# Three RMS norms of a hybrid decoder step: GpSimd scales half of the tile groups, the variance runs ahead of other set-up work, the result's rows get twelve slots and six banks

**Trace summary.** How to read it: one execution, slowest core, us unless ns; L and a number is a source line. 1 busy time by engine, 2 the same in 40 slices (tenths; PEclk the granted TensorE clock), 3 DMA queues, 4 the chain that set the end, 5 groups by cost and what they waited for, 6 DMA issues and landing times. The chain is left out here.

```text
span 2192.0 us, 41319 instructions
## 1 busy us (share of the span) xinstructions
PE 2075.0 (95%) x15033; PEld 1942.6 (89%) x15033; DVE 1443.3 (66%) x2666; ACT 1003.0 (46%) x1516; POOL 280.7 (13%) x425
## 2 busy tenths in 40 slices
PE   5999999999999999999999799999999999989996
PEld 3898989898988998998999799898989889879996
DVE  7554756556557484686655567877788788775544
ACT  3444444434433443353343336556456565554432
POOL 1010201010102011020100011131221211200000
PEclk9999999999999999999999799999999999999998
DMA  5574848585848567495975466576675765756851
GB/s 148 147 261 126 294 148 290 162 275 169 269 117 261 172 197 253 128 318 184 322 232 166 120 195 187 166 211 185 195 211 161 216 185 179 216 196 193 283 173 63
DMA packets 337098, 437.01 MB, mean 199 GB/s; under 512 B 17624, under 2 KB 296664, under 8 KB 335532
## 3 DMA queue, kind: packets, MB, share of 16 engines
q1 hardware_dynamic: 298316, 297.67, 44.5%
q0 software_dynamic: 38448, 137.76, 18.6%
q10 hardware_dynamic: 224, 0.05, 0.0%
HBM read 355.35 MB, written 80.06 MB: 199 GB/s over the span
## 5 line engine op out<-in xcount | busy, mean ns | idle before, releaser
L145 PE MATMUL bank<-xn_hi,w_hi 128*128 128x288 f32 x3584 | 1084.0, 302 | 24.9 <-issue 9.4
L146 PE MATMUL bank<-xn_lo,w_hi 128*128 128x288 f32 x3584 | 1065.2, 297 | 4.6 <-issue 4.6
L147 PE MATMUL bank<-xn_hi,w_lo 128*128 128x288 f32 x3584 | 1062.5, 296 | 0.0
L132 DVE TENSOR_TENSOR w_lo<-w_raw,w_hi 128x1024 fp32r<-128x1024 f32 x512 | 624.2, 1224 | 613.7 <-ACT w_hi L126 604.2
L126 ACT ACTIVATE w_hi<-w_raw 128x1024 fp32r<-128x1024 f32 x512 | 540.7, 1059 | 942.1 <-PE bank L147 842.6
L145 PEld LDWEIGHTS bank<-xn_hi,w_hi 128*128 128x128 f32 x3584 | 680.5, 190 | 51.8 <-issue 34.0
L147 PEld LDWEIGHTS bank<-xn_hi,w_lo 128*128 128x128 f32 x3584 | 682.2, 190 | 4.9 <-issue 4.9
L146 PEld LDWEIGHTS bank<-xn_lo,w_hi 128*128 128x128 f32 x3584 | 681.4, 190 | 5.6
L1268 DVE SCALAR_TENSOR_TENSOR state<-state,decay,bank 128x512 f32<-128x512 f32 x128 | 92.2, 741 | 0.0
L1894 POOL DMA_DIRECT2D out_ssm_s<-ssd_state x64 | 48.0, 756 | 309.6 <-DVE ssd_state L2327 246.5
L2164 ACT ACTIVATE ssd_state<-ssd_state,ssd_we 128x128 f32<-128x128 f32 x256 | 82.5, 413 | 0.0
(11 more groups left out here) (455 smaller groups left out, 2298.9 us busy)
## 6 DMA issues: line engine op xcount, KB each, us to landing
w_raw<-in_w_in_ab SPq DMA_DIRECT2D x224, 512.0 KB, 3.8
w_raw<-in_w_in_c SPq DMA_DIRECT2D x128, 512.0 KB, 4.1
w_raw<-in_w_out_ab SPq DMA_DIRECT2D x64, 512.0 KB, 4.5
w_raw<-in_w_out_c SPq DMA_DIRECT2D x64, 512.0 KB, 3.5
state<-in_state_gla POOLq DMA_DIRECT2D x32, 512.0 KB, 9.8
out_gla_s<-state POOLq DMA_DIRECT2D x32, 512.0 KB, 4.2
state<-in_state_mlstm_c POOLq DMA_DIRECT2D x32, 512.0 KB, 10.0
out_mc_s<-state POOLq DMA_DIRECT2D x32, 512.0 KB, 4.7
```

The source lines that it names most:

```text
L132: dve.tensor_tensor(core.w_lo[:, j], core.w_raw[:, j % RAW], core.w_hi[:, j].bitcast(F32), ALU.subtract).then_inc(ws["split"], 1)
L145: pe.matmul(banks[m][:, 0:T], core.w_hi[:, j, kk, col], hi[:, k], start=f, stop=False)
L146: pe.matmul(banks[m][:, 0:T], core.w_hi[:, j, kk, col], lo[:, k], start=False, stop=False)
L147: ins = pe.matmul(banks[m][:, 0:T], core.w_lo[:, j, kk, col], hi[:, k], start=False, stop=e)
```

**Old kernel.**

- Time, median of 3 runs (lowest, highest): 2191.18 us (2187.0, 2192.86)
- The profiled execution: its own time, and its span in the trace: 2193.48 us, 2192.0 us
- Busy share of TensorE, VectorE, ScalarE, GpSimd: 95%, 66%, 46%, 13%
- TensorE busy in 0 to 20, 20 to 40, 40 to 60 us (set-up): 13.72, 6.33, 12.06 us
- TensorE busy in 2160 to 2180 and 2180 to 2192 us (end): 7.79, 5.57 us
- Set-up: TensorE's total of the squares: starts at 22.20 us, 1.33 us for its two passes
- One group of four tiles: ScalarE's conversion, VectorE's subtraction: 1.16 us, 1.35 us
- One tile's scaling on VectorE, x16 in each norm: 0.51 us each, about 0.44 us apart
- Last store of the result issued: 2188.34 us

**Computes.**

```python
def _rms(x):
    return x * lax.rsqrt(jnp.mean(jnp.square(x), axis=-1, keepdims=True) + EPS)
def rmsnorm(x, w):
    return (_rms(x.astype(F32)) * w.astype(F32)).astype(x.dtype)
...
y, sg, sc, sn, sm, scv = ab_mixer(rmsnorm(x, p['norm_ab'][i]), ...)
x = x + y
y, ss, sv = c_mixer(rmsnorm(x, p['norm_c'][i]), ...)
x = x + y
return (rmsnorm(x, p['final_norm']), ...)
```

**Change tried.** In each norm VectorE now scales only groups 0 and 2, tile by tile. GpSimd scales groups 1 and 3 with multiplies over a whole group: by the weight as soon as the squares have been taken and the tile stored, and by the root once VectorE signals it. VectorE's subtractions come after both of its groups instead of between them. In set-up the variance is computed ahead of the masks and parameter copies, and at the join ahead of the gate's low part. In the output projection the sums of the squares stand ahead of the additions of the next two tiles. At the end the twelve blocks of rows have a slot each (four before) and go round six PSUM banks (three before).

```diff
@@ -191,6 +191,7 @@
         self.sq, self.var, self.r, self.tmp = sq, var, r, tmp
         self.ready, self.squared, self.scaled, self.high, self.var_ok, self.r0, self.done, self.sq_free, self.total = (
             sem(f"{tag}_{n}") for n in "x_ready squared scaled high variance r_first normed sq_free total".split())
+        self.root, self.weighted, self.pool_scaled = sem(f"{tag}_root"), sem(f"{tag}_weighted"), sem(f"{tag}_pool_scaled")
         self.stored = [sem(f"{tag}_x_stored{q}") for q in range(KT // 4)]
 
     def store(self, sp, dst, q):
@@ -224,29 +225,49 @@
             then()
         if self.y is None:
             for i in range(0, KT, 4):
-                act.wait_ge(self.scaled, i // 4 + 1)
+                act.wait_ge(self.pool_scaled if i % 8 else self.scaled, i // 8 + 1)
                 act.activation(self.core.xn_hi[:, i:i + 4], self.xT[:, i:i + 4], ACT.Copy).then_inc(self.high, 1)
 
-    def vector(self, dve, bank, steps):
+    def scale(self, eng, g, sem):
+
+        c = self.core
+        if self.y is None:
+            eng.wait_ge(self.stored[g], 16)
+        for k in range(4 * g, 4 * g + 4):
+            w = c.parT[:, self.wcol + k:self.wcol + k + 1]
+            x = self.xT[:, k]
+            ins = eng.scalar_tensor_tensor(x, x, w, self.r[:], ALU.mult, ALU.mult)
+        ins.then_inc(sem, 1)
+
+    def vector(self, dve, bank, steps, between=None):
         dve.wait_ge(self.total, 1)
         dve.tensor_scalar(self.var[:], bank[:, 0:T], 1.0 / D, EPS, ALU.mult, ALU.add).then_inc(self.var_ok, 1)
+        if between is not None:
+            between()
         dve.wait_ge(self.r0, 1)
         steps.then_wait(rsqrt_newton(dve, self.r[:], self.var[:], self.tmp[:], steps))
-        c = self.core
-        for k in range(KT):
-            if self.y is None and k % 4 == 0:
-                dve.wait_ge(self.stored[k // 4], 16)
-            w = c.parT[:, self.wcol + k:self.wcol + k + 1]
-            x = self.xT[:, k]
-            ins = dve.scalar_tensor_tensor(x, x, w, self.r[:], ALU.mult, ALU.mult)
-            if self.y is not None:
-                ins.then_inc(self.done, 1)
-            elif k % 4 == 3:
-                ins.then_inc(self.scaled, 1)
-            if self.y is None and k % 4 == 3 and k > 3:
-                self.rest(dve, k - 7)
+        dve.sem_inc(self.root, 1)
+        self.scale(dve, 0, self.scaled)
+        self.scale(dve, 2, self.scaled)
         if self.y is None:
-            self.rest(dve, KT - 4)
+            for g in range(4):
+                self.rest(dve, 4 * g)
+
+    def gpsimd(self, pool):
+
+        wide = lambda ap: ap.unsqueeze(2).broadcast_to([P, 4, T])
+        for g in (1, 3):
+            pool.wait_ge(self.squared, 4 * g + 4)
+            if self.y is None:
+                pool.wait_ge(self.stored[g], 16)
+            x = self.xT[:, 4 * g:4 * g + 4]
+            w = self.core.parT[:, self.wcol + 4 * g:self.wcol + 4 * g + 4]
+            pool.tensor_tensor(x, x, wide(w), ALU.mult).then_inc(self.weighted, 1)
+        pool.wait_ge(self.root, 1)
+        pool.wait_ge(self.weighted, 2)
+        for g in (1, 3):
+            x = self.xT[:, 4 * g:4 * g + 4]
+            pool.tensor_tensor(x, x, self.r[:].unsqueeze(1).broadcast_to([P, 4, T]), ALU.mult).then_inc(self.pool_scaled, 1)
 
     def rest(self, dve, k):
 
@@ -341,6 +362,8 @@
             wv = io["w_in_ab"][0].rearrange("(k p) c -> p k c", p=P)
             for c, src, n in ((0, 6144, 16), (32, 14352, 4), (64, 14356, 4)):
                 pool.dma_start(gw[0][:, :, c:c + n], wv[:, :, src:src + n]).then_inc(gw_in, 16)
+            pool.wait_ge(par_t, 5)
+            norm.gpsimd(pool)
 
         @block.vector
         def _(dve):
...
+            def masks_and_parameters():
+                dve.wait_ge(p_in, 16 * 7)
+                dve.wait_ge(p_in_pool, 16 * (len(plan) - 6))
+
+                dve.tensor_copy(par[96:128, 1].rearrange("p (two c) -> p two c", two=2),
+                                dsk[:].unsqueeze(2).broadcast_to([32, 2, 64])).then_inc(dex, 1)
...
+                dve.wait_ge(gw_hi, 1)
+                dve.tensor_tensor(gw[2][:], gw[0][:], gw[1][:].bitcast(F32), ALU.subtract).then_inc(gw_lo, 1)
+
+            norm.vector(dve, core.bank[4], st, masks_and_parameters)
             dve.sem_inc(ws["split"], RAW)
             split_lo(dve, core, ws, 0)
             dve.wait_ge(norm.done, KT // 4)
...
-        self.RS = 4
+        self.RS = 12
+        self.ring = [core.bank[i] for i in (5, 6, 7, 2, 3, 0)]
@@ -1478,6 +1505,7 @@
         if self.gw is not None:
             pool.dma_start(self.gw[:], self.io["w_in_c"][0].rearrange("(k p) c -> p k c", p=P)[:, :, 10240:10304]).then_inc(self.gw_in, 16)
             pool.wait_ge(self.gw_in, 16)
+        self.norm.gpsimd(pool)
 
     def t_group(self, pe, og, par):
         op = self.op
@@ -1505,23 +1533,21 @@
         if self.last:
 
             for f in range(4):
-                pe.wait_ge(norm.done, 4 * f + 4)
+                pe.wait_ge(norm.pool_scaled if f % 2 else norm.scaled, f // 2 + 1)
                 for j in range(3):
                     n = 3 * f + j
-                    if n >= 3:
-                        pe.wait_ge(self.y_rows[(n - 3) % 2], (n - 3) // 2 + 1)
+                    if n >= 6:
+                        pe.wait_ge(self.y_rows[n % 2], (n - 6) // 2 + 1)
                     for m in range(4):
                         w_ = P if j < 2 else TS
-                        i = pe.transpose(B[5 + n % 3][0:w_, m * P:(m + 1) * P], xT[:, 4 * f + m, j * P:j * P + w_], core.ident[:])
+                        i = pe.transpose(self.ring[n % 6][0:w_, m * P:(m + 1) * P], xT[:, 4 * f + m, j * P:j * P + w_], core.ident[:])
                     i.then_inc(self.turned, 1)
 
     def rows_out(self, eng, copy, n):
 
         k = P if n % 3 < 2 else TS
         eng.wait_ge(self.turned, n + 1)
-        if n >= self.RS:
-            eng.wait_ge(self.saved[n % self.RS], 16 * (n // self.RS))
-        copy(self.rows[0:k, n % self.RS], self.core.bank[5 + n % 3][0:k, :]).then_inc(self.y_rows[n % 2], 1)
+        copy(self.rows[0:k, n % self.RS], self.ring[n % 6][0:k, :]).then_inc(self.y_rows[n % 2], 1)
 
     def a_squares(self, act, tiles, n):
 
@@ -1576,31 +1602,37 @@
             split_lo(dve, core, ws, q0 + og + 1)
             if og == 0:
                 dve.wait_ge(self.x_in, 16)
-            self.v_group(dve, og, og)
             if og:
                 self.v_sums(dve, 0, 0)
+            self.v_group(dve, og, og)
         with dve.Fori(1, OG // 2 - 1) as pr:
             for par in range(2):
                 split_lo(dve, core, ws, pr * 2 + (q0 + par + 1))
+                self.v_sums(dve, pr * 4 + (2 * par - 2), 2 - 2 * par)
                 self.v_group(dve, pr * 2 + par, par)
-                self.v_sums(dve, pr * 4 + (2 * par - 2), 2 - 2 * par)
         for og in (OG - 2, OG - 1):
             if not (self.last and og == OG - 1):
                 split_lo(dve, core, ws, q0 + og + 1)
+            self.v_sums(dve, 2 * og - 2, 2 - 2 * (og % 2))
             self.v_group(dve, og, og % 2)
-            self.v_sums(dve, 2 * og - 2, 2 - 2 * (og % 2))
         self.v_sums(dve, KT - 2, 2)
-        if self.gw is not None:
-            dve.wait_ge(self.gw_hi, 1)
-            dve.tensor_tensor(self.wl, self.gw[:], self.wh.bitcast(F32), ALU.subtract).then_inc(self.gw_lo, 1)
-        norm.vector(dve, core.bank[4], st)
-        dve.wait_ge(norm.done, KT if self.last else KT // 4)
+
+        def gate_low():
+            if self.gw is not None:
+                dve.wait_ge(self.gw_hi, 1)
+                dve.tensor_tensor(self.wl, self.gw[:], self.wh.bitcast(F32), ALU.subtract).then_inc(self.gw_lo, 1)
+
+        norm.vector(dve, core.bank[4], st, gate_low)
+        if self.last:
+            dve.wait_ge(norm.scaled, 2)
+        else:
+            dve.wait_ge(norm.done, KT // 4)
         if self.last:
             for n in range(0, 12, 2):
                 self.rows_out(dve, dve.tensor_copy, n)
 
 
-def rest_buffers(core, tag, ctx, last, skip):
+def rest_buffers(core, tag, ctx, skip):
 
     sb = lambda n, s, d=F32: core.sb(f"{tag}_{n}", s, d, ctx)
     o2_hi, o2_lo = sb("o_hi", [P, KT, T], F32R), sb("o_lo", [P, KT, T], F32R)
...
-        *bufs, rows = rest_buffers(core, "oc", tmp, True, skip)
+        with ExitStack() as over:
+            rows = core.sb("oc_rows", [P, 12, 512], F32, over)
+        bufs = rest_buffers(core, "oc", tmp, skip)
```

More of the change, by code:

```diff
@@ L358, in _ @@
             norm.vector_sum(dve, KT - 1, 3)
[L359 to L374, removed]
@@ L375, in _ @@
-            dve.wait_ge(par_t, 5)
-            dve.wait_ge(gw_hi, 1)
-            dve.tensor_tensor(gw[2][:], gw[0][:], gw[1][:].bitcast(F32), ALU.subtract).then_inc(gw_lo, 1)
-            norm.vector(dve, core.bank[4], st)
+            def masks_and_parameters():
[3 more added lines that the diff above has]
+                                dsk[:].unsqueeze(2).broadcast_to([32, 2, 64])).then_inc(dex, 1)
```

(18 more changed lines are left out.)

**After the run.** Slower: a run takes 0.52% more time than it did.

The changed kernel takes 2202.7 us (median of 6 runs, 2199.47 to 2208.01), the kernel before 2192.74 us (6 runs, 2187.0 to 2194.33). The ratio is 1.0052, with a 95% interval of 1.0037 to 1.0067: it is slower by about 10 us. The profiled execution of the changed kernel took 2199.47 us, with a span of 2198.0 us.

The account below looks back on a forecast made before the run. TensorE was taken as busy nearly without a gap outside the norms; set-up (near 2.5 us), join (1 and about 0.5) and end (1 and 3) gain 8 us together if undisturbed. Predicted 2188 us, 2181 to 2196.

Parts of the forecast that it names:

- the overlap of the two engines: In set-up, join and end: GpSimd and VectorE work side by side; together 8 us gained if they do not disturb each other.
- the case without disturbance: All three norms: Pool and VectorE do not disturb each other, giving gains of 8 us together.
- The case of exclusion: Each norm: two 2.1 us Pool multiplies precede VectorE's subtractions; set-up and join lose 2 to 4 us each; 2196 us; chance 0.45.
- the 0.8 us forecast: Set-up: with the variance ahead of masks and parameters, VectorE's root comes about 0.8 us earlier.
- The 1 us forecast for sums: Join: two of four sums leave the tail, gaining 1 us.
- The halved scaling: Join: first subtraction stands behind eight scalings, leaving about 0.5 us gain; at the end, 6.96 us of scaling halves.
- 4 us had been forecast: End: 1 us from sums, 3 us more from halved scaling and no waits for stores, TensorE's transposes the limit.

**Why the prediction was wrong.**

The forecast was 2188 us, with 2181 to 2196 as the range; the kernel took 2202.7 us.

- **Main cause.** While GpSimd runs a two-operand multiply on SBUF, VectorE's operations with two full-width SBUF operands stand still, and the trace puts the wait into their durations. Eight scalings, 3.5 us before, took 8.24, 7.90 and 8.24 us in the three norms. With the root read from PSUM, and GpSimd working nearly as long, the same eight took 3.49 us, and the kernel 2194.12 us. With GpSimd's share undone and the rest of the change kept it took 2188.2 us; with GpSimd's share alone added to the kernel before, 2203.2 us. The Trainium skill's page SBUF — State Buffer, section "SBUF: two separate sides", says that the port pair shared by the two engines is held for a whole instruction and that the other engine blocks; the scalings of 2.9 us beside multiplies of 2.6 us agree.

- **The step that failed: the overlap of the two engines.** The sum of the forecast, a gain of 8 us, held only if GpSimd and VectorE did not disturb each other. They did, and in place of that gain came a loss of 10 us. The forecast had named this exclusion as the way to a slower kernel, at 2196 us and with a chance of 0.45, and set its likeliest time between the two cases. No row read from the trace before showed the two engines computing on SBUF side by side, so nothing spoke for the case without disturbance.

- **The case of exclusion was also mis-sized.** It let set-up and join lose 2 to 4 us each and the end gain 2; they lost 4.6 and 4.5, and the end gained 0.5. It counted two multiplies of 2.1 us in each norm. The multiply by the root takes 2.6 us, and eight scalings were held up by 4.4 to 4.7 us. And it left out the multiplies by the weight: in set-up they held two Newton steps (2.36 and 2.24 us instead of 0.46), at the join the gate's low part (3.11 instead of 1.22), at the end the last sums (2.83 instead of 1.02). Without them the kernel took 2195.29 us, 7 us less; the traces show 4.6 us of that, and the rest is open.

- **Set-up: the early variance worked, and then harmed.** With VectorE scaling everything, its first Newton step began at 29.45 instead of 30.09 us, near the 0.8 us forecast. With GpSimd's share the early variance did two things. The Newton step began at 29.40 us instead of the 29.90 it has with the variance in its old place. And the multiplies by the weight began at 27.77 instead of 25.91 us, since VectorE's copies of the norm's weights, which they need, now stand behind the variance. So two Newton steps fell into these multiplies, and the first projection started 4.6 us late; with GpSimd's share but the variance in its old place it was 2.5 us.

- **Join: no gain from the sums.** The 1 us forecast for sums moved ahead of the additions did not come: those additions were ready as soon as VectorE had split its weights, so the sums only changed places with them (4.17 us from the start of that split to TensorE's total of the squares, 4.07 before). The halved scaling was to leave 0.5 us; the gate product started 9.3 us after the first scaling instead of 4.9, and the stretch grew by 4.5 us.

- **End: right in size partly by luck, and then lost.** Slots, banks and sums were worth 4.1 us with VectorE scaling everything; 4 us had been forecast, but with the halved scaling counted in. With GpSimd's share 0.5 us was left: the first group was ready 6.6 us after the first scaling began (2178.78 to 2185.37), where 1.9 us had been enough.

**What to carry to other kernels.**

Before elementwise work is moved from VectorE to GpSimd, count which VectorE operations with two SBUF operands run in that time: the two engines took turns here, and a wide GpSimd operation held up whatever short one stood on the path. Where they must overlap, VectorE's second operand can come from PSUM; here that freed the scalings, but at 2194.12 us it was still no match for VectorE scaling everything (2188.2 us). Look at early "hidden" GpSimd work as closely as at the work on the path. A change of several parts is worth timing by parts: here a rest that gained 3.8 us was hidden under the one part that lost.

**What the runs showed of the hardware.**

One VectorE operation gets in between two queued GpSimd operations, so that a chain of short ones is not held to the end of GpSimd's queue but pays each wide operation in turn (scalings of 2.89, 2.86 and then 0.505 us). It holds the other way round as well: GpSimd's multiplies waited for a VectorE subtraction that had started 0.05 us earlier (5.95 us for two, 2.10 us for one alone).

A GpSimd multiply of 128x1152 fp32 took 2.10 us with a weight repeated along the row and 2.62 us with a root of 288 elements repeated four times, both not held up; VectorE's subtraction of that size takes 1.35 us. The Trainium skill's GPSIMD Engine Reference, section "Performance versus the Vector engine", gives 1.96 times VectorE's time for an addition of two fp32 tensors 2048 elements long: 2.62 / 1.35 = 1.94 agrees, and 2.10 / 1.35 = 1.56, with the repeated weight, is less.
